# Weights in blocks, gate products in column groups, sections shifted, and GpSimd work moved, in a one-layer hybrid decoder step

### What is the reference?

```python
def hybrid_layer(x, c, s_rec, s_conv, lb, w_ada, b_ada, w_in, w_conv, g_onorm, w_out, w_up, w_down):
    mod = jax.nn.silu(c) @ w_ada + b_ada                         # (b, 6D)
    sh1, sc1, g1, sh2, sc2, g2 = jnp.split(mod[:, None, :], N_MOD, axis=-1)
    h = rms_norm(x) * (1 + sc1) + sh1
    proj = h @ w_in                                               # (b, l, N_IN)
    q, fz, i, g, gb, gc, hv = jnp.split(proj, SPLITS, axis=-1)
    ...
    o_rec, s_rec_new = hgrn2_chunked(q.reshape(bsz, l, H_REC, DK), k, logf,
                                     i.reshape(bsz, l, H_REC, DV), s_rec)
    ...
    y_conv, s_conv_new = short_conv(gc * hv, s_conv, w_conv)
    o_conv = gb * y_conv
    mix = jnp.concatenate([o_rec, o_conv], axis=-1) @ w_out
    x = x + g1 * mix
    h2 = rms_norm(x) * (1 + sc2) + sh2
    x = x + g2 * (jnp.square(jax.nn.relu(h2 @ w_up)) @ w_down)
```

### What does the change do?

The weights arrive already cut into their 512-column blocks, each with one 16 KB run for a partition. Twelve products of which nothing is read are left out behind the four modulation blocks. The gate blocks are multiplied in four column groups of 128 outputs each, with 32 rows of conditioning (15 of them zero), and their bias comes from one small tile that is loaded once. The normalization's scaling of rows 4 to 15 goes from GpSimd to ScalarE, the residual add of `mixed` from GpSimd to VectorE. Sections of the list get a bias of their priority from `ORDER`, and the model's costs are changed, so that the order on the engines changes.

```diff
+ORDER = {'n1': -275, 'n2': -30, 'n3': -285, 'm0': -40, 'm1': -45, 'm2': -85, 'm3': -100, 'ms': 30, 'smp': 0, 'ada': -170, 'ada4': 115, 'nn': 30, 'up0': 25, 'up1': -40, 'u1': 60, 'u2': -75, 'u3': 45, 'dn': 400}
...
+                if o.fn.lock:
+                    cost += max(0.0, locked["pool" if e == "dve" else "dve"] - t)
+                    locked[e] = t + cost
...
-    wada_d = din("w_ada", [1024, 6144]); bada_d = din("b_ada", [6144])
+    wada_d = din("w_ada", [12, 128, 8, 512]); bada_d = din("b_ada", [6144])
...
     def wv(w_ap, c0):
-        return w_ap.rearrange("(k p) n -> p k n", p=128)[:, :, c0:c0 + 512]
+        return w_ap[c0 // 512]
...
-        A("sp", f_dma(row[0:17, :], bada_d[b_ * 512:(b_ + 1) * 512].partition_broadcast(17)), r=names, w=[row], chan="auto")
-        A("pe", f_mm([(bk[0:17, :], scT[:, k, :], t[:, k, :], k == 0, k == 7) for k in range(8)]), r=names + ["scT"], w=[bk])
-        A("dve", f_tt(row[0:17, :], bk[0:17, :], row[0:17, :], ALU.add), r=[bk, row], w=[row])
...
+        A("pe", f_mm([(bk[32 * j:32 * j + 32, 0:128], sc32[:, k, :], t[:, k, j * 128:(j + 1) * 128], k == 0, k == 7)
+                      for k in range(8) for j in range(4)], tiles=3), r=names + ["scT"], w=[bk])
+        A("dve", f_tt(row[:, 0:128], bk[:, 0:128], gbias[:, gi, half, :], ALU.add), r=[bk] + [f"gb{gi}{j}" for j in range(4)], w=[row])
...
-        if pool:
+        if False:
             A("pool", f_tt(dst, src, c.to_broadcast([128, 1024]), ALU.mult, pool=True), r=[sname, cn], w=[dname])
...
-                A("pool", f_tt(x[:, half], x[:, half], o[:, :], ALU.add, pool=True), r=[x, o], w=[x])
+                A("dve", f_tt(x[:, half], x[:, half], o[:, :], ALU.add), r=[x, o], w=[x])
...
-    bk = bank()
-    t, names = ADA[3]
-    A("pe", f_mm([(bk[0:17, :], scT[:, k % 8, :], t[:, k % 8, :], True, True) for k in range(12)]), r=names + ["scT", "mod3"], w=[bk])
...
-    mixer(T[1], mid={0: sample, 1: lambda: norm1(T[2].subs, h0, "h0", ["W6"])})
-    mixed(T[0])
-    mixed(TS)
-    for b_ in (6, 8, 7, 9, 10, 11):
-        ada(b_)
+    with later("u1"):
+        mixer(T[1], mid={0: lambda: at("smp", sample), 1: lambda: at("n2", norm1, T[2].subs, h0, "h0", ["W6"])})
+    at("m0", mixed, T[0])
+    at("ms", mixed, TS)
+    with later("ada"):
+        for b_ in (6, 8, 7, 9, 10, 11):
+            ada(b_)
```

More of the change, by code:

```diff
@@ L1 @@
 import math
-from contextlib import ExitStack
+from contextlib import ExitStack, contextmanager
 import numpy as np
@@ L270, in arrange @@
         busy_to = cold_to = 0.0
+        locked = {"dve": 0.0, "pool": 0.0}
         queue = {"sp": [], "pool": [], "act": []}
@@ L480, in _, with _c @@
                 run("sp", t)
-def _c(fn, cost, nbytes=0):
+def _c(fn, cost, nbytes=0, lock=False):
     fn.cost = cost
+    fn.lock = lock
     fn.nbytes = nbytes
@@ L495, in _ps, with f_mm @@
     return isinstance(x, Lz) and x.v.name[0:3] == "ps#"
-def f_mm(specs):
+def f_mm(specs, tiles=1):
     specs = list(specs)
@@ L506, in fn @@
         return ins
-    return _c(fn, cost)
+    return _c(fn, cost / tiles)
 def f_tr(specs):
@@ L539, in f_tt @@
     n = _n(out)
-    cost = 0.16 + n * 0.00104
-    if pool:
[L542 to L545, removed]
+    return _c(lambda e: e.tensor_tensor(out=_r(out), in0=_r(in0), in1=_r(in1), op=op), 0.2 + n * 0.0019 if pool else 0.16 + n * 0.00104,
+              lock=pool or not (_ps(in0) or _ps(in1)))
 def f_ts(out, in0, s1, s2, op0, op1=None):
-    cost = 0.24 + _n(out) * (0.0006 if _ps(in0) else 0.001)
+    cost = 0.24 + _n(out) * 0.0006
+    lock = not _ps(in0)
     if op1 is None:
-        return _c(lambda e: e.tensor_scalar(out=_r(out), in0=_r(in0), scalar1=s1, scalar2=None, op0=op0), cost)
-    return _c(lambda e: e.tensor_scalar(out=_r(out), in0=_r(in0), scalar1=s1, scalar2=s2, op0=op0, op1=op1), cost)
+        return _c(lambda e: e.tensor_scalar(out=_r(out), in0=_r(in0), scalar1=s1, scalar2=None, op0=op0), cost, lock=lock)
+    return _c(lambda e: e.tensor_scalar(out=_r(out), in0=_r(in0), scalar1=s1, scalar2=s2, op0=op0, op1=op1), cost, lock=lock)
 def f_stt(out, in0, scalar, in1, op0, op1):
     return _c(lambda e: e.scalar_tensor_tensor(out=_r(out), in0=_r(in0), scalar=scalar, in1=_r(in1), op0=op0, op1=op1),
-              0.26 + _n(out) * (0.00085 if _ps(in0) or _ps(in1) else 0.00106))
+              0.22 + _n(out) * 0.00102, lock=not (_ps(in0) or _ps(in1)))
 def f_scan(out, d0, d1):
-    return _c(lambda e: e.tensor_tensor_scan(out=out, data0=d0, data1=d1, initial=0.0, op0=ALU.mult, op1=ALU.add), 0.16 + _n(out) * 0.00208)
+    return _c(lambda e: e.tensor_tensor_scan(out=out, data0=d0, data1=d1, initial=0.0, op0=ALU.mult, op1=ALU.add), 0.16 + _n(out) * 0.00208,
+              lock=True)
 def f_copy(out, in_):
@@ L596, in build_program @@
     cc_d = din("cc", [17, 1024]); lbnd_d = din("lbnd", [2, 512])
-    wada_d = din("w_ada", [1024, 6144]); bada_d = din("b_ada", [6144])
-    win_d = din("w_in", [1024, 3584]); wconv_d = din("w_conv", [3, 512]); gon_d = din("g_onorm", [512])
-    wout_d = din("w_out", [1024, 1024]); wup_d = din("w_up", [1024, 4096]); wdn_d = din("w_down", [4096, 1024])
+    wada_d = din("w_ada", [12, 128, 8, 512]); bada_d = din("b_ada", [6144])
+    win_d = din("w_in", [7, 128, 8, 512]); wconv_d = din("w_conv", [3, 512]); gon_d = din("g_onorm", [512])
+    wout_d = din("w_out", [2, 128, 8, 512]); wup_d = din("w_up", [8, 128, 8, 512]); wdn_d = din("w_down", [8, 128, 8, 512])
     gfin_d = din("g_final", [1024]); cF_d = din("constF", [128, NCF]); cB_d = din("constB", [128, 256])
@@ L694, in build_program @@
     ucarry = place("ucarry", [128, 4, 2], parts=4); ucar = place("ucar", [128, 4, 32]); uco = place("uco", [128, 4, 32])
-    scT = place("scT", [128, 8, 17], BF16)
+    sc32 = place("scT", [128, 8, 32], BF16); scT = sc32[:, :, 0:17]
+    gbias = place("gbias", [128, 2, 2, 128], region=False)
     g_lo = cur[0]
@@ L754, in wv @@
     def wv(w_ap, c0):
-        return w_ap.rearrange("(k p) n -> p k n", p=128)[:, :, c0:c0 + 512]
-    wdn_v = wdn_d.rearrange("(a k p) n -> a p k n", k=8, p=128)
+        return w_ap[c0 // 512]
     def load_w(dst, dname, src, prio=0, slack=0.0):
@@ L806, in build_program @@
       r=["kd0", "kd1", "cB"], w=[bk])
-    A("act", f_acopy(scT[:], bkb[:, 0:256].rearrange("p (a b) -> p a b", b=32)[:, :, 0:17]), r=[bk], w=["scT"])
+    A("dve", f_memset(sc32[:], 0.0), w=["scT"])
+    A("act", f_acopy(scT, bkb[:, 0:256].rearrange("p (a b) -> p a b", b=32)[:, :, 0:17]), r=[bk], w=["scT"])
     for i in range(2):
@@ L835, in gate_cols @@
         half = b_ % 2
+        gi = 0 if b_ < 6 else 1
         bk = bank()
         row = P.take("tmpo")
-        A("sp", f_dma(row[0:17, :], bada_d[b_ * 512:(b_ + 1) * 512].partition_broadcast(17)), r=names, w=[row], chan="auto")
-        A("pe", f_mm([(bk[0:17, :], scT[:, k, :], t[:, k, :], k == 0, k == 7) for k in range(8)]), r=names + ["scT"], w=[bk])
-        A("dve", f_tt(row[0:17, :], bk[0:17, :], row[0:17, :], ALU.add), r=[bk, row], w=[row])
-        gi = 0 if b_ < 6 else 1
-        A("sp", f_dma(gate_d[gi][:, half * 512:(half + 1) * 512], row[0:17, :], nbytes=34816), r=[row], w=[f"gate{gi}{half}"], chan="out")
+        A("pe", f_mm([(bk[32 * j:32 * j + 32, 0:128], sc32[:, k, :], t[:, k, j * 128:(j + 1) * 128], k == 0, k == 7)
+                      for k in range(8) for j in range(4)], tiles=3), r=names + ["scT"], w=[bk])
+        A("dve", f_tt(row[:, 0:128], bk[:, 0:128], gbias[:, gi, half, :], ALU.add), r=[bk] + [f"gb{gi}{j}" for j in range(4)], w=[row])
+        for j in range(4):
+            A("sp", f_dma(gate_d[gi][:, half * 512 + j * 128:half * 512 + (j + 1) * 128], row[32 * j:32 * j + 17, 0:128], nbytes=8704),
+              r=[row], w=[f"gate{gi}{half}{j}"], chan="out")
+    gates_of = lambda gi: [f"gate{gi}{half}{j}" for half in range(2) for j in range(4)]
     def gate_rows(gi, dst, dname):
-        A("sp", f_dma(dst, gate_d[gi][0].partition_broadcast(128), nbytes=524288), r=[f"gate{gi}0", f"gate{gi}1"], w=[dname], chan="auto")
+        A("sp", f_dma(dst, gate_d[gi][0].partition_broadcast(128), nbytes=524288), r=gates_of(gi), w=[dname], chan="auto")
     def gate_rows_s(gi, dst, dname):
         A("sp", f_dma(dst, gate_d[gi][1:17].unsqueeze(1).to_broadcast([16, 8, 1024]), nbytes=524288),
-          r=[f"gate{gi}0", f"gate{gi}1"], w=[dname], chan="auto")
+          r=gates_of(gi), w=[dname], chan="auto")
     def norm_rows(src, sname, dst, dname, col, pool):
@@ L1232, in wdn @@
     def wdn(dh, a):
-        load_w(W[WDN[dh][a]][:, :, :], [f"W{WDN[dh][a]}"], wdn_v[a][:, :, dh * 512:(dh + 1) * 512])
+        load_w(W[WDN[dh][a]][:, :, :], [f"W{WDN[dh][a]}"], wdn_d[2 * a + dh])
     for b_ in (0, 2, 1, 3):
@@ L1247, in build_program @@
         win(which)
+    for j in range(4):
+        for gi in range(2):
+            A("sp", f_dma(gbias[32 * j:32 * j + 32, gi, :, :], AP(bada_d.tensor, 2048 + gi * 3072 + j * 128, [[0, 32], [512, 2], [1, 128]])),
```

(51 more changed lines are left out.)

### What did one profiled run look like?

How to read it: one execution, slowest core, us unless ns; L and a number is a source line. 1 busy time by engine, 2 the same in 40 slices (tenths; PEclk the granted TensorE clock), 3 DMA queues, 4 the chain that set the end, 5 groups by cost and what they waited for, 6 DMA issues and landing times.

```text
span 872.1 us, 14981 instructions; the slowest of 8 cores (864.4 to 872.1 us)
## 1 busy us (share of the span) xinstructions
PE 813.9 (93%) x4791; PEld 404.0 (46%) x4791; DVE 416.0 (48%) x799; ACT 367.2 (42%) x731; POOL 215.5 (25%) x242
## 2 busy tenths in 40 slices
PE   1399899799999999999998999999999999999996
PEld 0244445544455544444443444444444444444474
DVE  1135958887688576854410354223343233333143
ACT  4257656765577647342221143431333412340131
POOL 6012522556545432511240310011000111001110
PEclk9999999999999999999999999999999999999999
DMA  9999765556579999999889420321003200021021
GB/s 158 182 160 201 126 146 102 130 158 180 171 168 191 199 182 190 161 183 217 187 164 172 123 97 1 121 98 49 25 1 121 98 36 37 1 90 55 26 74 50
DMA packets 72213, 105.31 MB, mean 121 GB/s; under 512 B 2964, under 2 KB 58076, under 8 KB 72136
## 3 DMA queue, kind: packets, MB, share of 16 engines
q0 software_dynamic: 39200, 40.96, 33.5%
q1 hardware_dynamic: 32936, 63.39, 22.4%
HBM read 120.71 MB, written 22.49 MB: 164 GB/s over the span
## 4 chain that ended last, share of the span: by engine, by line
PE 83%; DMA 9%; DVE 3%; issue 2%; POOL 1%; ACT 1%; another core or an unknown queue 0%; DVEq 0%; ACTq 0%; POOLq 0%; SPq 0%
PE ps L505 82%; DMA W<-w_in 5%; DMA W<-w_down 2%; PE ps L516 2%; DMA x<-x 1%; DVE csb L556 1%; DVE h L552 0%; ACT nb L535 0%; POOL W L576 0%; POOL xr L576 0%; POOL mx L576 0%; DVE mx L545 0%; POOL R L545 0%; DVE SS L545 0%
## 5 line engine op out<-in xcount | busy, mean ns | idle before, releaser
L505 PE MATMUL ps<-h,W 128*128 128x512 bf16 (+1 forms) x2048 | 413.2, 360 | 3.4 <-DMA W<-w_in 1.8
L505 PEld LDWEIGHTS ps<-h,W 128*128 128x128 bf16 x2048 | 187.5, 98 | 207.4 <-issue 8.6
L505 PE MATMUL ps<-W,uT 128*128 128x512 bf16 (+1 forms) x1120 | 239.0, 375 | 3.1 <-DMA W<-w_down 3.1
L545 POOL TENSOR_TENSOR x<-x,tmpo 128x512 f32<-128x512 f32 x66 | 85.0, 1289 | 422.2 <-DVE tmpo L545 420.8
L535 ACT ACTIVATE sb<-ps 128x512 bf16<-128x512 f32 (+1 forms) x177 | 94.7, 539 | 205.5 <-PE ps L505 194.2
L505 PEld LDWEIGHTS ps<-W,uT 128*128 128x128 bf16 x1120 | 109.5, 98 | 128.0 <-issue 5.9
L545 DVE TENSOR_TENSOR uT<-sb,ps 128x512 bf16<-128x512 bf16 (+1 forms) x160 | 96.6, 607 | 129.2 <-ACT sb L535 124.1
L545 DVE TENSOR_TENSOR tmpo<-ps,G 128x512 f32<-128x512 f32 (+1 forms) x67 | 45.5, 680 | 155.8 <-PE ps L505 114.0
L535 ACT ACTIVATE nb<-x 128x1024 bf16<-128x1024 f32 x46 | 48.4, 1053 | 157.7 <-POOL x L545 61.9
L505 PE MATMUL ps<-W,mx 128*128 128x512 bf16 x256 | 58.6, 379 | 0.9 <-DVE SS L545 0.9
L552 DVE TENSOR_SCALAR h<-ps,modT 128x256 bf16<-128x256 bf16 x128 | 43.6, 402 | 27.8 <-PE ps L516 27.6
(11 more groups left out here) (149 smaller groups left out, 636.7 us busy)
## 6 DMA issues: line engine op xcount, KB each, us to landing
x<-x SPq DMA_DIRECT2D x51, 512.0 KB, 5.7
x<-xp SPq DMA_DIRECT2D x28, 512.0 KB, 6.9
W<-w_up POOLq DMA_DIRECT2D x8, 1024.0 KB, 24.6
W<-w_down POOLq DMA_DIRECT2D x8, 1024.0 KB, 31.0
yp<-x SPq DMA_DIRECT2D x16, 512.0 KB, 2.6
W<-w_in POOLq DMA_DIRECT2D x7, 1024.0 KB, 57.6
XA<-w_ada POOLq DMA_DIRECT2D x6, 1024.0 KB, 15.2
W<-w_ada POOLq DMA_DIRECT2D x4, 1024.0 KB, 13.7
```

Of the source, the lines that this page charges most:

```text
L505: ins = e.matmul(_r(o_), lhsT=_r(l_), rhs=_r(r_), start=st, stop=sp_, skip_group_check=True)
L545: return _c(lambda e: e.tensor_tensor(out=_r(out), in0=_r(in0), in1=_r(in1), op=op), cost)
```

### How long did it take before?

| what | value |
|---|---|
| median of 3 runs | 874.58 us |
| the profiled execution's own time | 873.96 us |
| its span on the slowest core | 872.1 us (864.4 to 872.1 over the cores) |
| TensorE (PE) busy | 813.9 us, 93% |
| VectorE (DVE) busy | 416.0 us, 48% |
| ScalarE (ACT) busy | 367.2 us, 42% |
| GpSimd (POOL) busy | 215.5 us, 25% |
| share of TensorE in the chain that ended last | 83% |
| share of DMA in that chain | 9% |
| the DMA queue that GpSimd fills: packets, data | 39200, 40.96 MB, 33.5% of 16 engines |

### What happened to the run time?

The kernel now needs 3.1% more time.

The changed kernel takes 901.41 us (median of 8 runs, 899.14 to 903.72) against 874.28 us: a ratio of 1.0312, 95% interval 1.03 to 1.0323. It is 27 us slower; the prediction said 863 us.

What follows compares the result with a forecast made beforehand. TensorE was taken to set the time, with the gains lying before 200 us. From 874.6 us, 4 (gates), 5 (gaps), 1.5 (clock) and 1 (blocks) came off: 863 us, 8 times in 10 between 852 and 873.

Steps and rivals of the forecast that it cites:

- The blocks' term: At the start, waiting for weights: one long run per partition instead of eight short ones brings it earlier; 1 us taken.
- The twelve products: Before the first tile's projections: 5.3 us of products only fill time until weights land; taking them out gives about 0.
- The gate products: On TensorE's path: four column groups side by side cut 7.6 to 2.6 us; 4 us taken, since each part loads weights.
- The gaps and the clock: Between 40 and 200 us: shifted sections win 5 us of 13.7 us of TensorE gaps and 1.5 us of lower clock.
- The rival, an overloaded VectorE: From 160 to 200 us: VectorE, given 34 residual adds, delays mixer tiles; about 878 us; chance of any slower end 0.15.

### Why was the prediction wrong?

**The main cause.** Storing the weights in blocks cost 26 us. With the old layout put back and nothing else changed, so with the same order on every engine, the changed kernel took 874.6 us, by the ratio 1.0014 of the kernel before, instead of 901.4. The kernel's transfers share the DMA engines between the queue of weights and the queue of row loads and small transfers. Blocks turn the weights' 39,200 packets of 1.04 KB on average (40.96 MB) into 6,048 of 6.8 KB. While both queues have work, they move nearly one packet for one: from 52 to 56 us, 523 of weights and 495 of the other queue with the old layout, 99 and 95 with blocks. So each packet of the row queue waits behind a longer one. Row loads beside weight loads landed in 22.1 us instead of 10.1. ScalarE and VectorE, which run in fixed order, stood 10.9 us each before such rows, and TensorE 8.4 and 9.3 us behind them.

The Trainium skill's page "DMA: Bandwidth & Descriptors" (section "Queues, rings and completion order") says that a DMA engine serves the queues that have work in turn, a packet at a time. The runs agree: the counts above are nearly one to one, and gathered blocks that are still read in runs of 2 KB (39,200 packets again) took 873.4 us, so the run length counts.

**Why late rows became TensorE time.** Blocks alone, in the kernel before, delayed the rows too (21.2 us in the median) and still made it 5.5 us faster (869.2 us). The changed kernel adds small transfers to the row queue: 512 bias pieces of 512 bytes just when w_in is loaded, and 68 gate pieces of 512 bytes for each gate block in place of 17 of 2 KB. Row loads queue behind them: the first row of tile 1, for which ScalarE stands, landed in 13.0 us with blocks alone and in 21.2 us in the changed kernel. With the order unchanged, bias loads in 128 pieces of 2 KB brought that row in 12.3 us and the time from 901.4 to 893.7 us, and gate stores cut to one row each (the sample rows then take the prompt's gate) the time to 882.6 us. By the ratios, 1.0312 to 1.0086, these pieces beside long ones are 20 of the 26 us, if they cost nothing beside short ones; the kernel with them cut and the old layout was not run. The other 6 us remain with them cut: the changed order still waits for late rows, ScalarE 6.3 us before 100 us, and TensorE 10.7 us between 450 and 500 us behind a ScalarE that waits for rows of x1.

**The blocks' term, 1 us to the good.** The prediction let blocks act on the start alone. The step that failed was to ask only when the weights arrive ("if by pieces it comes some us earlier"). That half was right and undersized: the fourth w_in block came 4.7 us earlier. The other queue's share of the same engines was left out, and it decided the sign.

**The twelve products, 0 us.** The prediction held that the twelve unread products only fill time until the weights land, so that leaving them out wins nothing. That was right in kind. The wait for w_in appears in their place, 5.4 us between 40 and 60 us; no slow clock followed, the granted clock is 1.00 up to 80 us.

**The gate products, 4 us.** The prediction counted on products in four column groups side by side. The products fell by 5.0 us, from 7.6 to 2.6. The step that failed was to price only TensorE's part of the new gates. With them in the kernel before, the time was 882.3 us with the old layout and some 898 us with blocks (896 to 905, three times), against 874.3 and 869.2 us without them; part of that is the order that the planner made for them.

**The gaps and the clock, 6.5 us.** The step that failed was to take 5 of the 13.7 us of gaps, and 1.5 us of clock, as won because sections are shifted, with no look at what the new order waits for. With the old layout put back, TensorE's work fell from 813.9 to 806.5 us and its idle time rose by 8.2 us (66.4 instead of 58.2 in the span). The gaps moved. From 80 to 120 and from 160 to 200 us they shrank, from 3.85 and 5.02 to 1.1 and 1.4 us, but these windows of that run show new ones:

```profile
120.00:160.00 40.00, 34.37 (x409) 23.41 (x408) 30.92 (x64) 32.57 (x65) 12.95 (x17) 0.96 0.86 154
450.00:500.00 50.00, 42.84 (x208) 19.55 (x207) 11.89 (x24) 12.62 (x27) 8.54 (x6) 0.93 0.57 119
```

In the kernel before, TensorE was busy 40.00 us from 120 to 160 us and 46.93 us from 450 to 500 us. The waits for w_down grew from 3.1 to 7.2 us; those loads land in 44.6 us instead of 31.0. With the shifts set to zero and the blocks kept, the kernel took 897 to 899 us, so the shifts are not the loss either.

**The rival, an overloaded VectorE, 878 us.** The prediction named as the way to a slower end that VectorE, with the residual adds added, makes the mixer tiles late. The direction came true, the mechanism did not. From 160 to 200 us VectorE is busy 28.97 us, less than the 35.22 before. Where it holds TensorE up, near 330 us, it stands 10.9 us waiting for a row.

**What stays open.** With the old gates in the changed kernel, blocks kept, the time was 886.4 us, 17 us over the kernel before with blocks alone. That plan has none of the added small pieces and still loses, so how the loss splits between pieces and order depends on the plan. The moved GpSimd work was not tried alone.

### What carries over to other kernels?

Here longer runs for one queue made every packet of the other queue on the same DMA engines wait longer: before making bulk loads coarser, look at what else is loaded beside them, and at which in-order engine stands before it. Many small pieces in the queue of a critical load were cheap beside short packets and dear beside long ones; bring them in fewer, wider rows (here 8 us) or, which was not tried, outside the bulk load. When a change keeps every engine's order, undo it alone: here that one run gave the whole loss.

### What was not expected of the hardware?

Eight loads of 32 KB took 19.7 us each (median) beside weight blocks in the changed kernel, and 6.9 us beside the short pieces, with the old layout put back and the same order.

Blocks made the weights themselves faster: with the order of before unchanged, the median w_up block landed in 20.4 us instead of 24.6.

With GpSimd's scaling and residual adds moved away, VectorE's own operations became shorter: the scan of 512 columns took 1237 ns instead of 1421 on average, and the convolution's multiply-add 750 instead of 835 ns (the changed kernel with the old layout against the kernel before). With blocks alone, and GpSimd's work as before, they took 1483 and 835 ns. Over all runs the scan took 1315 to 1483 ns with GpSimd's work as before and 1219 to 1278 with it moved, the multiply-add 835 to 853 and 748 to 753 ns. No run moved that work alone, so this cause is likely but not shown.
